# Regrouping the twenty attention heads of block 2 on TensorE

## The chip, the cores and the metric

The kernel runs on 1 core of one Trainium2 chip. The metric is the device time of one launch in microseconds (us). The kernel before takes 1721.68 us, the median of 3 runs (1721.42 to 1724.37).

## The reference, cut to what matters

The reference is two transformer blocks over 256 tokens of width 1024. Block 1 (dilated-window attention, retention, memory attention, a mixture of 32 experts) is not touched. Block 2 has two layers. Each layer is a feed-forward half, a mixer, and another feed-forward half, and the mixer is this:

```python
def _token_mixers(...):            # x: 256 tokens x 1024
    a, b, c, d = split(x @ w_in)   # 2208 columns
    window = softmax(q k^T + ALiBi, with a sink) v        # 4 heads, q/k 64 wide
    mla    = softmax(q k^T / sqrt(96)) v                  # 4 heads, q/k 96 wide, from latents
    axial  = softmax(rope(q) rope(k)^T / 8) v             # 4 heads, q/k 64 wide
    diff   = rms(softmax(q1 k1^T) v - lam * softmax(q2 k2^T) v)   # 4 heads of two halves, q/k 32 wide
    return concat(window, mla, axial, diff) @ w_out
```

(In outline, not in the reference's own lines.) A differential head is thus two softmaxes over the same values; the second is scaled by `lam` and subtracted, and the four results are normalised before the output projection.

## The kernel before, in words

Tokens lie in two tiles of 128 partitions (`NT = 2`). Each softmax is a `Unit` (20 in a layer, `units2`); a differential head is two units with `half` 0 and 1. The order of units is window 0 to 3, differential 4 to 11, axial 12 to 15, MLA 16 to 19. Two units make a pair, and the loops over pairs are called turns here: turn `p` has `a = 2p` and `b = 2p + 1`. Nothing plans the order of the work. Every engine has its own instruction list, written out by hand in `pe_heads` (L2555), `act_heads` (L2600) and `dve_heads` (L2636), and the lists wait for each other on counting semaphores: `sc_ps` (logits in PSUM), `lg_ok` (DVE has read them), `ex_ok` (exponentials done), `pt_ps` and `pt_ok` (transposed, copied to SBUF), `pv_ps` (values done), `o_ok` (output written).

A unit goes through these steps.

- TensorE, logits (`pe_scores`, L2421): q k^T of both token tiles into one of the banks 0, 1 and 6. In the instruction list an f32 matmul is two instructions. Differential q and k have 32 rows, at partition 32 (n mod 4), so a pair uses two of the four 32-row groups of the array.
- VectorE, `logits` (L2645): unit by unit, adds the bias and takes the row maximum (L2656, once for each token tile), or for units without bias only the maximum (L2648).
- ScalarE, `exponentials` (L2613).
- TensorE, `probs_T` (L2573): four transposes into bank 2 or 3.
- ScalarE, `copied` (L2620): bank to SBUF, three buffers in turn.
- TensorE, `values` (L2442): into bank 4 for even and bank 5 for odd units.
- VectorE, `inverse` (L2640) and `output` (L2676, for the second half of a differential head L2664 and L2671).

Between these steps the lists call `between(u)` and `behind(u)`: work of the same layer that the heads of later turns need, hung in where the author placed it. On TensorE, `between` transposes more q and k groups in turn 1 (`group`, L1654), multiplies MLA queries in turn 2 (L1668) and MLA keys and values in turn 3 (L1673), transposes MLA q and k in turns 4 and 5 (L1733), and transposes finished outputs for the output projection in units 14, 17 and 19 (`pe_cat_T`, L1579). All of these write **bank 7**, and each waits until the one before it has been read out of bank 7: by VectorE (`group` L1893; `keys_values` L1904 and L1905; L1931), or by ScalarE (the MLA queries, L1789, in ScalarE's `between`, which comes after `copied(u)`). The three `cat` transposes are read by ScalarE (L1795) and then VectorE (`tail`, L1963).

TensorE's list in a turn before is: `probs_T(a)`, `probs_T(b)`, `between(a)`, `values(a-2)`, `values(b-2)`, `between(b)`, logits of units a+4 and b+4. VectorE's list in a turn is: `inverse`, `logits(a+2)`, `between(a)`, `logits(b+2)`, `behind(a)`, `output(a-2)`, `output(b-2)`, `between(b)`, `behind(b)`.

After the differential heads, VectorE sums squares (L1940 to L1942, `behind(13)`), GpSimd takes the inverse root (L605), VectorE scales (L1945, L1948, `behind(14)`), and only then does GpSimd split the first two chunks of the output projection's weights into a high and a low part (L2057 and L560, 512 columns at a time). TensorE's `pe_out_first` (called as `drain`) needs GpSimd's first chunk, and the second quarter of the projection (in `pe_out`, L1612, after the last `cat` transposes) needs its second. GpSimd also rotates q and k (L1989 to L1994) with scratch in `tmp2`.

## Time and profile before

| | |
|---|---|
| runs | 1721.42, 1721.68, 1724.37 us |
| the profiled execution | 1721.88 us, of which the span of the trace is 1720.1 us |
| TensorE busy | 1570.1 us (91% of the span) |
| VectorE, ScalarE, GpSimd busy | 941.3, 620.2, 222.3 us |
| granted TensorE clock, mean | 0.959 of full speed |
| the twenty heads of layer 0 | about 945 to 996 us in the span |
| the twenty heads of layer 1 | about 1451 to 1502 us in the span |

The page of the profile gives busy times and the chain that ended last. The timeline of one engine lists its instructions in order (start, duration, what, and in brackets how long the engine stood idle before it and what released it). The stretches view gives each engine's busy time and the granted clock between two times. A row of a matmul ends when its result is out, so rows of TensorE overlap; the distance from one start to the next is the time that a group takes.

### The profile page before, as it was taken

The page shows a single profiled execution, that of the slowest core. Times are in us where ns is not written, and L with a number is a line of the kernel's source. Part 1 is how long each engine was busy: PE and PEld are TensorE (multiplying, and loading weights), DVE is VectorE, ACT ScalarE, POOL GpSimd, SP SyncE. Part 2 cuts the span into 40 slices and gives each one's busy share as a digit, 9 for nine tenths or more (in the row PEclk, how much of TensorE's full clock was granted, in tenths as well). Part 3 has the DMA queues.
Part 4 walks back from the last instruction along what each step waited for, and adds up shares of the span by engine and source line. Part 5 has one row for each costly group of instructions (what it writes and reads, how often), then busy time and mean ns, then how long its engine had stood idle before and what let it go on. Part 6 is the DMA issues. An engine that isn't in the chain of part 4 may idle for free.

```text
span 1720.1 us, 29742 instructions
## 1 busy us (share of the span) xinstructions
PE 1570.1 (91%) x11784; PEld 1200.5 (70%) x11793; DVE 941.3 (55%) x1553; ACT 620.2 (36%) x963; POOL 222.3 (13%) x243
## 2 busy tenths in 40 slices
PE   9989999767577677999999999999999999999998
PEld 6778985333233323688888788888888887788887
DVE  5575543111111111577786767777777776677767
ACT  5465431100010010344443743334433444643342
POOL 0232110000000000100015331000110105421001
PEclk9999999888888868899999999999999999999999
DMA  9514579999999999975545155533745445065511
GB/s 395 197 72 153 193 308 407 426 426 426 425 426 426 425 426 426 370 273 183 185 167 210 40 203 202 192 123 136 300 183 187 170 193 196 27 242 191 190 37 50
DMA packets 61111, 421.65 MB, mean 245 GB/s; under 512 B 7024, under 2 KB 16080, under 8 KB 17360
## 3 DMA queue, kind: packets, MB, share of 16 engines
q1 hardware_dynamic: 59280, 409.13, 60.1%
q10 hardware_dynamic: 1728, 11.03, 1.8%
q8 instruction: 79, 1.29, 0.3%
q14 instruction: 24, 0.20, 0.0%
HBM read 419.08 MB, written 1.05 MB: 244 GB/s over the span
## 4 chain that ended last, share of the span: by engine, by line
PE 70%; DMA 10%; SPq 7%; DVE 5%; issue 4%; POOL 2%; ACT 2%; DVEq 0%; POOLq 0%; ACTq 0%
PE bank L1174 17%; PE bank L1225 12%; DMA ring<-in_we 10%; PE bank L1176 9%; PE bank L2276 7%; SPq L2124 6%; PE bank L2205 5%; PE bank L701 3%; PE bank L1588 2%; PE bank L2302 2%; PE bank L675 2%; PE bank L730 2%; PE bank L1195 1%; PE bank L1163 1%; PE bank L720 1%
## 5 line engine op out<-in xcount | busy, mean ns | idle before, releaser
L1174 PE MATMUL bank<-xhl,whu 128*128 128x512 f32 x1280 | 451.9, 396 | 0.0
L1176 PE MATMUL bank<-xhl,wlu 128*128 128x256 f32 x1280 | 357.5, 279 | 0.0
L1174 PEld LDWEIGHTS bank<-xhl,whu 128*128 128x128 f32 x1280 | 240.3, 188 | 57.9
L1176 PEld LDWEIGHTS bank<-xhl,wlu 128*128 128x128 f32 x1280 | 241.1, 188 | 3.3
L997 DVE TENSOR_TENSOR wlu<-ring,whu 128x2048 fp32r<-128x2048 f32 x84 | 192.5, 2292 | 43.9 <-ACT whu L992 43.9
L992 ACT ACTIVATE whu<-ring 128x2048 fp32r (+1 forms) x88 | 167.2, 1903 | 2.7 <-DMA ring<-in_wf 2.7
L997 DVE TENSOR_TENSOR wld<-ring,whd 128x1024 fp32r<-128x1024 f32 x80 | 98.9, 1236 | 113.3 <-ACT whd L992 113.3
L701 PE MATMUL bank<-ring,xg 128*32 128x256 f32 x1424 | 104.5, 433 | 38.1 <-DMA ring<-in_we 38.1
L992 ACT ACTIVATE whd<-ring 128x1024 fp32r (+1 forms) x80 | 84.8, 1061 | 128.5 <-PE bank L1225 128.5
L1297 ACT ACTIVATE sg<-sg 128x256 f32<-128x256 f32 x80 | 33.5, 418 | 265.9 <-DVE sg L1382 265.9
L2276 PE MATMUL bank<-ring_r,xTh 128*128 128x512 f32 x384 | 109.8, 397 | 4.6 <-DVE ring_r L530 2.5
L701 PEld LDWEIGHTS bank<-ring,xg 128*32 128x32 f32 x1424 | 44.3, 120 | 93.7 <-DMA ring<-in_we 65.1
L886 DVE TENSOR_TENSOR hmid<-hact,bank 128x128 f32<-128x128 f32 x32 | 9.2, 287 | 178.7 <-ACT hact L771 178.7
L720 PE MATMUL bank<-ring,hTe 128*32 128x256 f32 x832 | 70.9, 474 | 37.8 <-DMA ring<-in_we 30.3
L1005 POOL TENSOR_TENSOR wlu<-ring,whu 128x512 fp32r<-128x512 f32 x16 | 21.2, 1352 | 568.9 <-DVE wlu L997 447.4
L745 DVE COPY yg<-bank 32x256 f32<-32x256 f32 x64 | 27.2, 424 | 120.0 <-PE bank L720 119.6
L1225 PE MATMUL bank<-whd,hh 128*128 128x512 f32 x288 | 91.2, 398 | 0.0
L1225 PE MATMUL bank<-whd,hl 128*128 128x512 f32 x288 | 91.0, 397 | 0.0
L1225 PE MATMUL bank<-wld,hh 128*128 128x512 f32 x288 | 90.6, 396 | 0.0
L2276 PEld LDWEIGHTS bank<-ring_r,xTh 128*128 128x128 f32 x384 | 71.3, 188 | 22.5 <-issue 3.2
L530 DVE TENSOR_TENSOR ring_r<-ring,ring_r 128x2048 fp32r<-128x2048 f32 x26 | 59.6, 2291 | 49.5 <-ACT ring_r L522 49.5
L1074 POOL TENSOR_TENSOR x<-x,ln 128x512 f32<-128x512 f32 x40 | 55.3, 1395 | 219.7 <-DVE wlu L997 192.6
(404 smaller groups left out, 2739.3 us busy)
## 6 DMA issues: line engine op xcount, KB each, us to landing
ring<-in_we SPq DMA_DIRECT2D x141, 1024.0 KB, 26.8
ring<-in_wf SPq DMA_DIRECT2D x88, 1536.0 KB, 6.5
ring<-in_w SPq DMA_DIRECT2D x52, 1024.0 KB, 5.0
more<-in_we SPq DMA_DIRECT2D x51, 1024.0 KB, 25.7
ring<-in_w SPq DMA_DIRECT2D x32, 256.0 KB, 3.7
ln<-in_ln ACTq DMA_DIRECT2D x6, 1024.0 KB, 5.6
bias<-in_bias ACTq DMA_DIRECT2D x2, 2048.0 KB, 10.2
bias<-in_bias SPq DMA_DIRECT2D x1, 2048.0 KB, 20.0
```

What stands on the lines that cost most here:

```text
L530: ins = eng.tensor_tensor(slot_r[n % SLOTS1][:, part], slot[n % SLOTS1][:, part], high1[n % 2][:, part].bitcast(F32), ALU.subtract)
L701: ins = pe.matmul(bank[4 + e % 2][q * CAP:(q + 1) * CAP, 0:2 * P], xg[:, k, e * CAP:(e + 1) * CAP], w[:, kk, q], start=(k == 0), stop=(k = ...
L720: ins = pe.matmul(bank[6][q * CAP:(q + 1) * CAP, 0:2 * P], hTe[:, e % 2, k * CAP:(k + 1) * CAP], w[:, kk, q], start=(k == 0), stop=(k == 3 ...
L992: act.activation(dst[:], ring[:, bass.ds(ring_tile(t) + first, D if down else 2 * D)], ACT.Copy).then_inc(wh_ok, 1)
L997: eng.tensor_tensor(dst[:], ring[:, bass.ds(ring_tile(t) + first, D if down else 2 * D)], src[:].bitcast(F32), ALU.subtract).then_inc(done, 1)
L1074: ins = pool.tensor_tensor(x[:, i, cols], x[:, i, cols], ln[:, n // 4, cols], (ALU.mult, ALU.add)[n // 4])
L1174: pe.matmul(into[:].rearrange("p (a s) -> p a s", a=2), whu[p][:, cols], xhl[:, :, k], start=(k == 0), stop=False, skip_group_check=True)
L1176: ins = pe.matmul(into[:, 0:S], wlu[p][:, cols], xh[:, k], start=False, stop=(k == KD - 1), skip_group_check=True)
L1225: ins = pe.matmul(bank[2 * i + c][:], v[p][:, tok(i)], w[p][:, c * 512:(c + 1) * 512], start=False, stop=False, skip_group_check=True)
L2124: sp.dma_start(slot[s], src).then_inc(e_land[s], 16)
L2205: ins = pe.matmul(bank[sel + 2 * i + c0 // 512][:, 0:c1 - c0], v[:, k, tok(i)], w[:, kk, c0:c1], start=(k == 0 and m == 0), stop=(k == KD ...
L2276: ins = pe.matmul(bank[banks[2 * i + h]][:], v[:, k, tok(i)], w[:, kk, h * 512:(h + 1) * 512], start=(k == 0 and m == 0), stop=(k == KD - ...
```

## The change

The logits of the eight differential units are issued in two groups of four: units 4 to 7 at the end of turn 0 and 8 to 11 at the end of turn 2, in the four 32-row groups and in banks 1, 6, 0 and 5. Turns 1 and 3 have no logits. Bank 5 is free for that because the values of a pair now go into the two halves of bank 4. TensorE's turn becomes `probs_T(a)`, `probs_T(b)`, `between(a)`, `between(b)`, `values` of the pair a-2, logits if any; the last pair's values come ahead of `drain`. VectorE's turn becomes `inverse` of a pair in one instruction, `logits(a+2)`, `logits(b+2)`, `between(a)`, `between(b)`, `behind(a)`, `output` of the pair, `behind(b)`. The output of a pair is one multiply over both units; for a differential head it is one multiply into a scratch (`halves`, in `tmp2`) and one add. Because that scratch is also GpSimd's, VectorE waits once for the first rotation. The whole diff:

```diff
--- before.py
+++ after.py
@@ -431,10 +431,13 @@
 
         order = [0, 2, 1, 3, *range(4, 12), 12, 14, 13, 15, 16, 17, 18, 19]
         units2 = [units2[n] for n in order]
+        OUT_AT = [(n * 64 if n < 4 else 768 + (n - 4) // 2 * 64 if n < 12 else 512 + (n - 12) * 64 if n < 16
+                   else 256 + (n - 16) * 64) for n in order]
+        halves = tmp2[:, 1024:1280].rearrange("p (u i d) -> p u i d", u=2, i=NT)
 
 
         for us, banks in ((units1[:AH], [0, 1] * (AH // 2)),
-                          (units2, [0, 1, 6] * 6 + [0, 1])):
+                          (units2, [0, 1, 6, 0] + [1, 6, 0, 5] * 4)):
             seen = {}
             for n, b in enumerate(banks):
                 us[n].bank, us[n].after = b, seen.get(b)
@@ -444,6 +447,8 @@
         AHEAD1 = {0: (0, 1), **{u: (u + 1,) for u in range(1, AH - 1)}}
         FIRST2 = (0, 1)
         PAIRS2 = UNITS2 // 2
+        VALUES2 = 4
+        SCORES2 = {0: (4, 5, 6, 7), 2: (8, 9, 10, 11), 4: (12, 13), 5: (14, 15), 6: (16, 17), 7: (18, 19)}
         DIFF_DONE = order.index(11) + 1
 
 
@@ -1964,7 +1969,7 @@
                                                        catTh[:, k].bitcast(F32), ALU.mult, ALU.subtract)
                     ins.then_inc(t_out, 1)
 
-                dve_heads(dve, st, units2, l * UNITS2 + UNITS1, between, behind, evacs[2])
+                dve_heads(dve, st, units2, l * UNITS2 + UNITS1, between, behind, evacs[2], l * 2 + 1)
                 tail(2)
                 dense_low(dve, run, 2)
                 tail(3)
@@ -2432,14 +2437,15 @@
                                        lg[:, u % 2, i, t * P:(t + 1) * P], ident[:])
             ins.then_inc(pt_ps, 1)
 
-        def pe_values(pe, u, n, unit, pT, keep=1):
+        def pe_values(pe, u, n, unit, pT, keep=1, dst=None):
             pe_keep(pe, 4 + u % 2, keep)
             pe.wait_ge(pt_ok, n + 1)
+            dst = bank[4 + u % 2] if dst is None else dst
             rows = 32 if unit.dv <= 64 else P
             for i in range(NT):
                 for t in range(NT):
                     for r in range(0, P, rows):
-                        ins = pe.matmul(bank[4 + u % 2][r:r + rows, i * unit.dv:(i + 1) * unit.dv],
+                        ins = pe.matmul(dst[r:r + rows, i * unit.dv:(i + 1) * unit.dv],
                                         pT[:, t, i * P + r:i * P + r + rows], unit.v[t],
                                         start=(t == 0), stop=(t == NT - 1), skip_group_check=True)
             ins.then_inc(pv_ps, 1)
@@ -2574,9 +2580,11 @@
                                            lg_ring[u % 4][:, i, t * P:(t + 1) * P], ident[:])
                 ins.then_inc(pt_ps, 1)
 
-            def values(u):
-                pe.wait_ge(o_ok, n0 + u - 1)
-                pe_values(pe, u, n0 + u, units[u], pT_ring[u % 3], 0)
+            def values(a):
+                pe.wait_ge(o_ok, n0 + a)
+                for j in range(2):
+                    pe_values(pe, a + j, n0 + a + j, units[a + j], pT_ring[(a + j) % 3], 0,
+                              bank[VALUES2][:, j * P:(j + 1) * P])
 
             pe.wait_ge(ex_ok, n0)
             between(0)
@@ -2587,15 +2595,13 @@
                 probs_T(b)
                 if p:
                     between(a)
+                between(b)
+                if p:
                     values(a - 2)
-                    values(b - 2)
-                between(b)
-                if p + 2 < PAIRS2:
-                    scores((a + 4, b + 4))
-            pe.wait_ge(pt_ok, n0 + UNITS2 - 1)
+                if p in SCORES2:
+                    scores(SCORES2[p])
+            values(UNITS2 - 2)
             drain()
-            values(UNITS2 - 2)
-            values(UNITS2 - 1)
 
         def act_heads(act, units, n0, between, behind):
 
@@ -2633,11 +2639,21 @@
                         exponentials(u + 2)
                     copied(u)
 
-        def dve_heads(dve, st, units, n0, between, behind, after_first):
-
-            def inverse(u):
-                dve.wait_ge(ex_ok, n0 + u + 1)
-                st.then(dve.reciprocal(rden4[:, u % 4], den8[:, u % 8]))
+        def dve_heads(dve, st, units, n0, between, behind, after_first, rotated):
+
+            def pair_out(a):
+                c = min(OUT_AT[a:a + 2])
+                apart = abs(OUT_AT[a + 1] - OUT_AT[a])
+                c0 = c // (2 * apart) * (2 * apart)
+                return cat2[:, :, c0:c0 + 2 * apart].rearrange("p i (u x) -> p u i x", u=2)[:, :, :, c - c0:c - c0 + 64]
+
+            def pair_of(ring, a):
+                n = ring.shape[1]
+                return ring[:, a % n:a % n + 2]
+
+            def inverse(a):
+                dve.wait_ge(ex_ok, n0 + a + 2)
+                st.then(dve.reciprocal(pair_of(rden4, a), pair_of(den8, a)))
 
             def logits(u):
                 unit, n, lg = units[u], n0 + u, lg_ring[u % 4]
@@ -2657,24 +2673,22 @@
                                                    unit.sink if unit.sink is not None else 3e38, ALU.add, ALU.min, nmax4[:, u % 4, i:i + 1])
                 ins.then_inc(lg_ok, 1)
 
-            def output(u):
-                unit, n, b = units[u], n0 + u, u % 2
-                if unit.half == 1:
+            def output(a):
+                first = units[a]
+                factors = pair_of(rden4, a).unsqueeze(3).to_broadcast([P, 2, NT, 64])
+                src = bank[VALUES2][:, 0:2 * P].rearrange("p (u i d) -> p u i d", u=2, i=NT)
+                if first.half is None:
+                    dve.wait_ge(pv_ps, n0 + a + 2)
                     st.sync()
-                    st.then(dve.tensor_scalar(nrd[:, b], rden4[:, u % 4], nlam[:, 0:1], None, ALU.mult))
-                dve.wait_ge(pv_ps, n + 1)
+                    dve.tensor_tensor(pair_out(a), src, factors, ALU.mult).then_inc(o_ok, 2)
+                    return
                 st.sync()
-                src = bank[4 + b][:, 0:NT * unit.dv].rearrange("p (i d) -> p i d", i=NT)
-                if unit.half == 1:
-                    dve.wait_ge(o_ok, n)
-                    for i in range(NT):
-                        ins = dve.scalar_tensor_tensor(unit.out[:, i], src[:, i], nrd[:, b, i:i + 1], unit.out[:, i],
-                                                       ALU.mult, ALU.add)
-                        if i < NT - 1:
-                            st.then(ins)
-                else:
-                    ins = dve.tensor_tensor(unit.out, src, bc(rden4[:, u % 4], unit.dv), ALU.mult)
-                ins.then_inc(o_ok, 1)
+                second = pair_of(rden4, a)[:, 1]
+                st.then(dve.tensor_scalar(second, second, nlam[:, 0:1], None, ALU.mult))
+                dve.wait_ge(pv_ps, n0 + a + 2)
+                st.sync()
+                st.link(dve.tensor_tensor(halves, src, factors, ALU.mult))
+                dve.tensor_tensor(first.out, halves[:, 0], halves[:, 1], ALU.add).then_inc(o_ok, 2)
 
             logits(0)
             after_first()
@@ -2683,24 +2697,20 @@
             logits(2)
             logits(3)
             between(1)
+            dve.wait_ge(rope_ok, rotated)
             for p in range(1, PAIRS2):
                 a, b = 2 * p, 2 * p + 1
                 inverse(a - 2)
-                inverse(b - 2)
                 if p + 1 < PAIRS2:
                     logits(a + 2)
+                    logits(b + 2)
                 between(a)
-                if p + 1 < PAIRS2:
-                    logits(b + 2)
+                between(b)
                 behind(a)
                 output(a - 2)
-                output(b - 2)
-                between(b)
                 behind(b)
             inverse(UNITS2 - 2)
-            inverse(UNITS2 - 1)
             output(UNITS2 - 2)
-            output(UNITS2 - 1)
 
         def ret_rows(h, blk):
             r = 64 * (h % 2)
```

## Rows read from the trace of the kernel before

**Rows 1.** The page, its part on the chain that ended last, by engine.
```profile
PE 70%; DMA 10%; SPq 7%; DVE 5%; issue 4%; POOL 2%; ACT 2%; DVEq 0%; POOLq 0%; ACTq 0%
```

**Rows 2.** Stretches: us, busy (instructions) of PE, PEld, DVE, ACT, POOL, granted clock, DMA.
```profile
951.50:979.10 27.60, 26.83 (x516) 19.28 (x517) 19.55 (x84) 20.04 (x66) 3.78 (x13) 1.00 0.08 32
400.00:500.00 100.00, 69.59 (x746) 34.45 (x736) 13.69 (x41) 9.31 (x29) 0.00 (x0) 0.86 1.01 426
```

**Rows 3.** Timeline of TensorE, turn 1 of layer 0 and the start of turn 2.
```profile
954.02 0.66 PE L2573 MATMUL bank<-ident,lg_d 128*128 128x128 f32 x4 [0.75 <-ACT xT L2620]
954.52 0.60 PE L1654 MATMUL bank<-ident,proj 128*128 128x128 f32 x4
955.05 1.10 PE L2442 MATMUL bank<-proj,xT 128*32 128x64 f32 x64
956.08 0.66 PE L1654 MATMUL bank<-ident,proj 128*128 128x128 f32 x4
956.66 1.13 PE L2421 MATMUL bank<-qkT 32*128 32x256 f32 x8
957.73 1.12 PE L2573 MATMUL bank<-ident,lg 128*128 128x128 f32 x8
```

**Rows 4.** Timeline of TensorE, layer 0: turn 7, start of turn 8, a row of turn 9.
```profile
981.36 0.60 PE L2573 MATMUL bank<-ident,lg_d 128*128 128x128 f32 x4
981.80 0.60 PE L1579 MATMUL bank<-ident,cat 128*128 128x128 f32 x4
982.33 1.10 PE L2442 MATMUL bank<-proj,xT 128*32 128x64 f32 x64
983.36 1.99 PE L2421 MATMUL bank<-qkT 96*128 96x256 f32 x8
985.19 1.04 PE L2573 MATMUL bank<-ident,lg 128*128 128x128 f32 x8
...
988.65 0.66 PE L2573 MATMUL bank<-ident,lg_d 128*128 128x128 f32 x4 [0.36 <-ACT pT_c L2620]
```

**Rows 5.** Timeline of VectorE, layer 0: logits, reads of bank 7, tails.
```profile
952.24 0.07 DVE L2656 DVE_READ_ACCUMULATOR2_ANT small<- 128x1 f32 x1
...
955.15 0.69 DVE L1893 TENSOR_SCALAR qkT<-bank 128x512 f32<-128x512 f32 x1 [0.96 <-PE bank L1654]
...
965.65 0.42 DVE L1904 COPY km<-bank 128x256 f32<-128x256 f32 x1 [1.12 <-PE bank L1673]
...
968.79 0.42 DVE L2656 CUSTOM_DVE_ANT_0 lg_c<-bank,bias 128x256 f32<-128x256 f32 x1
...
969.49 0.08 DVE L2656 DVE_READ_ACCUMULATOR2_ANT small<- 128x1 f32 x1
...
986.17 0.87 DVE L1963 SCALAR_TENSOR_TENSOR xo<-bank,colw,catTh 128x256 fp32r<-128x256 f32 x2
...
989.35 0.88 DVE L1963 SCALAR_TENSOR_TENSOR xhl<-bank,colw,catTh 128x256 fp32r<-128x256 f32 x2 [1.60 <-ACT catTh L1795]
```

**Rows 6.** Timeline of ScalarE, layer 0: copy of the transposes, MLA queries, exponentials.
```profile
959.64 0.57 ACT L2620 ACTIVATE xT<-bank 128x512 f32<-128x512 f32 x1
960.18 0.49 ACT L1789 ACTIVATE qm<-bank 128x384 f32<-128x384 f32 x1
960.57 0.50 ACT L2613 ACTIVATE lg_d<-lg_d,small 128x256 f32<-128x256 f32 x1
```

**Rows 7.** Timeline of GpSimd, layer 0: first and last group of the weight split.
```profile
984.36 2.28 POOL L2057 CAST high<-ring 128x512 fp32r<-128x512 f32 x4 [1.25 <-DVE cat L1948]
...
994.01 5.02 POOL L560 TENSOR_TENSOR ring_r<-ring,high 128x512 fp32r<-128x512 f32 x4
```

**Rows 8.** Timeline of TensorE, layer 0: start of the drain, start of the second quarter.
```profile
991.85 0.70 PE L1588 MATMUL bank<-high,catTh 128*128 128x512 f32 x2 [0.84 <-POOL ring_r L560]
...
999.18 0.70 PE L1588 MATMUL bank<-high,catTh 128*128 128x512 f32 x2
```

**Rows 9.** Timeline of TensorE, layer 1: start of the drain.
```profile
1497.72 0.70 PE L1588 MATMUL bank<-high,catTh 128*128 128x512 f32 x2 [0.85 <-POOL ring_r L560]
```

## The prediction

> **What bounds the kernel now.** I read the chain that ended last by engine, then the stretch of block 2's heads, then the timelines there. TensorE holds 70% of the chain [rows 1], and where the heads run it is busy 26.83 of 27.60 us at the full clock while VectorE and ScalarE are busy about 20 [rows 2]. TensorE's list hardly waits: in turn 1 each group follows the last one's start by its own length, and the one idle stretch, 0.75, is a ScalarE copy [rows 3]. What to see is how that comes about. The transposes at 954.52 write bank 7, VectorE reads it from 955.15 to 955.84 [rows 5], and the next writer of bank 7 starts at 956.08, after 1.03 of values [rows 3]: the values are the cover of the read. A second chain meets TensorE at the drain, which waits 0.84 for GpSimd's weight split [rows 8]; its last group ends at 999.03 [rows 7], 0.15 before the second quarter of the projection starts [rows 8]. So the end of the stage hangs on TensorE's list and, through the last differential output, on GpSimd. Layer 1 repeats layer 0 (drain wait 0.85) [rows 9].
>
> **The parts, layer 0.** Prices first. Logits of two units in two row groups take 1.07 (956.66 to 957.73) [rows 3]; two MLA units, which cannot share the array, 1.83 [rows 4]. Values of a pair take 1.03. Four transposes take 0.44 before other transposes and 0.53 before work of another tile shape [rows 4]. A hand-over of bank 7 through VectorE takes 1.32 from the transposes' start to the read's end (954.52 to 955.84) [rows 3, 5] and an estimated 0.06 back to TensorE; less the transposes' own 0.5, TensorE waits 0.9 where nothing stands between.
>
> *Turn 0, four units' logits.* In four row groups, 16 instructions. The trace has no such group: if all four stream together it takes 1.07, as two do now; if only two do, 2.14. I take 1.1, nearest the row of two groups. The group must wait for bank 0, so for VectorE's logits of unit 3, read at 952.31 [rows 5]; it ends at 953.5, the transposes of unit 2 at 953.9, and those of unit 3 start at 954.02 as before, since ScalarE's copy releases them [rows 3]. Cost 0; the 0.75 idle covers it. If two stream together it is 0.65 late. The Trainium skill, "TensorE: Matmul & The Clock Gate", section "Measured speedup vs the span model", gives 3.07 times for four row tiles; by it the group would take 4 x 0.92 / 3.07 = 1.2, and the sum would be at most 0.2 a layer more.
>
> *Turn 1.* The logits of units 6 and 7 go: -1.07. `between(3)` now stands right behind `between(2)`: wait +0.9, the values no longer cover it. With a few hundredths for fewer changes of tile shape: **-0.25**.
>
> *Turn 2.* Logits of four units at its end for 1.1 instead of two for 1.07. The second MLA queries need bank 7, which ScalarE reads after `exponentials(6)` and `copied(4)`. Counted from the turn's start, VectorE needs 0.45 for the output of pair 0 (estimate from the 0.42 of a 128x256 read of PSUM [rows 5]), 0.15 for the inverse (estimate; two small instructions) and 0.8 for unit 6's logits (0.70 a unit, 968.79 to 969.49, and 0.1 to ScalarE [rows 5]); then two exponentials of 0.50, a copy of 0.54 and the queries' copy of 0.49 [rows 6]: 3.5. TensorE arrives after the transposes and queries at about 2.35 (0.95 and 1.4, estimates: it passes them without idling today). Wait and group: **+1.15**.
>
> *Turn 3.* -1.07 for the logits that moved; the MLA keys and values hand bank 7 over through two VectorE copies (0.42 each, overlapping [rows 5]): +0.9. **-0.15**.
>
> *Turn 4.* The wait is longer. VectorE reads both units' logits before it reads bank 7, and starts them only when the output of pair 4 is done, although four units' logits have lain ready since turn 2. From the turn's start: output 0.75 (a multiply of 0.42 and an add, estimated 0.3), inverse 0.15, logits 1.4, the read 0.69, back 0.06: 3.05. TensorE is there at 1.4. **+1.65**.
>
> *Turn 5.* The logits are early enough here; a plain hand-over, **+0.85**.
>
> *Turns 6 and 7* have nothing behind each other in bank 7: 0. The output of pair 10 as multiply and add is 0.15 slower than the two halves now. GpSimd's chain starts 3.4 late (3.25 from TensorE, 0.15 from this).
>
> *Turn 8.* `between(17)` needs VectorE's first tail out of bank 7. It starts 0.98 after the turn does (985.19 to 986.17) and takes 0.87 [rows 4, 5]; the values that now cover it come later. TensorE is there at 0.97: **+0.95**.
>
> *Turn 9.* `between(19)` needs the second tail, which even now starts only after a 1.60 wait for ScalarE [rows 5]: +1.05. The last values use the bank of the values just before them and wait for that output: +0.5. Against this, the last values ahead of the drain fill its 0.84 [rows 8], the 0.36 on a ScalarE copy goes [rows 4], and three changes of tile shape at 0.09 go. **+0.05**.
>
> Sum: -0.25 + 1.15 - 0.15 + 1.65 + 0.85 + 0.95 + 0.05 = **+4.25 a layer**. At the second quarter GpSimd is 3.4 late, TensorE 4.25, so TensorE decides. Inverses of a pair in one instruction save VectorE about 0.1 a turn, counted in the estimates. VectorE's wait for the rotation costs 0: TensorE needs the same rotation for the transposes at 954.52, so it is over by then; were it late, at most the 1.6 from VectorE's arrival (about 952.9) to there. No DMA moves; later work shifts as a whole. Two layers: +8.5 on the profiled execution's 1721.88 (span 1720.1 and 1.78 around it), 1730.4; the median of the runs lies 0.2 below it: **1730.2**.
>
> Bounds. Hand-overs: between 0.7 (the read alone) and 0.9, at eight waits down to -1.6 a layer. Turn 4's extra: 0 if the logits get in earlier, -0.8. Logits groups: 0 to +1.5. So from +1.85 to +5.75 a layer, 1725.4 to 1733.2.
>
> **The rivals.** *Faster, 8%.* TensorE's own sum decides, because bank 7 is read by the time TensorE comes for it. Then only the two logits groups count, -2.14 a layer up to the last differential output, +0.15 there; GpSimd's chain, on which the second quarter waits today, moves by -2.0. Two layers: 1717.7. It decides from the point where a hand-over takes no longer than the transposes' own 0.5; against it stands the 1.32 [rows 3, 5]. For it speaks the change of tile shape, at 0.09 each: one a turn goes, six up to there, 1716.6. The Trainium skill, "TensorEngine Tiling (Array Packing)", section "Key Properties", says such a change drains TensorE; the 0.09 agrees, and it is too small to pay for a wait of 0.9.
>
> *No change, 13%.* Hand-overs at their lower bound, turn 4 without its extra, and the tile changes in full (0.4): +1.4 a layer, 1724.5. For it: VectorE is idle 30% of the stretch [rows 2]; against it, its list is in order, and the idle time lies ahead of TensorE's results.
>
> *The four row groups do not stream together (the change doesn't do what it says), 14%.* +0.65 in turn 0 and +0.85 in turn 2: 1733.2. For it: 16 loads of weights have to be hidden instead of 8. Against: two groups do share well, 1.07 against 1.83 [rows 3, 4].
>
> *The clock falls, 6%.* TensorE would be busy about 85% of the stage. It holds 1.00 at 97%, and 0.86 is granted where it is busy 70% [rows 2]. At 0.86 some 45 us of matmuls a layer would take 7 more, part of it in the new waits: up to 1744.
>
> **How the numbers follow.** A measurement of this kernel tells about 0.2%, 3.4 us, from no change: the line of no change ends at 1725.1. The forecast has 59%. Faster 8%; same 13%; slower 59 + 14 + 6 = 79%. The range takes in the forecast with its bounds, no change at 1724.5 and the unpacked logits, somewhat beyond: 1723.8 to 1734.5, and leaves out the faster case and the clock, 14%.
>
> **What would show it.** In the profile after, the four-unit logits should be 16 instructions in about 1.1 with the transposes of unit 3 still near 954; TensorE should stand idle 0.9 before `between(3)` and `between(11)` with the read of bank 7 as releaser, about 1.7 before `between(9)`, and about 1 before the second and third `cat` transposes; the drain should not wait for GpSimd, and the second quarter should start about 4 us later in the layer. It is wrong if `between(b)` follows `between(a)` without idle time, or if the four-unit group takes 2 us, or if the second quarter waits for GpSimd.

## The result, and the profile after

The changed kernel takes 1734.4 us (median of 4 runs, 1732.8 to 1735.4) against 1722.0 before (1721.4 to 1724.4): ratio 1.0069, interval 1.0057 to 1.0081, so slower by 12.4 us. The profiled execution took 1734.27, its span 1732.5.

The page's chain of waits adds up to some 14% only in this trace, so it decides nothing here:

```profile
PE 12%; POOL 1%; issue 1%; DVE 0%; ACT 0%; POOLq 0%; DVEq 0%; ACTq 0%
```

The stretch of the heads, the same one as in [rows 2] (columns as there), shows where the loss begins: TensorE is busy 21.58 of 27.60 instead of 26.83, at the same full clock. The work has not become dearer, it is waited for.

```profile
951.50:979.10 27.60, 21.58 (x380) 15.31 (x381) 17.76 (x70) 18.61 (x60) 5.21 (x18) 1.00 0.12 51
```

What it waits for stands in TensorE's timeline of layer 0 (line numbers are those of the changed kernel, 5 or 6 more than before in this part). These are the rows with an idle time, the row behind the first group of four units' logits, the drain's first, and the second quarter of layer 1:

```profile
953.97 1.15 PE L2426 MATMUL bank<-qkT 32*128 32x256 f32 x16 [1.04 <-DVE small L2672]
955.05 0.66 PE L2579 MATMUL bank<-ident,lg_c 128*128 128x128 f32 x4
...
957.41 0.66 PE L1659 MATMUL bank<-ident,proj 128*128 128x128 f32 x4 [0.79 <-DVE qkT L1898]
...
962.43 1.56 PE L1673 MATMUL bank<-ring,cT 128*128 128x384 f32 x4 [1.02 <-ACT qm L1794]
...
968.82 1.12 PE L1678 MATMUL bank<-ring,cT 128*128 128x512 f32 x2 [0.85 <-DVE vm L1910]
...
973.96 0.64 PE L1738 MATMUL bank<-ident,km 128*96 128x128 f32 x4 [1.52 <-DVE qkT L1936]
...
978.94 0.64 PE L1738 MATMUL bank<-ident,km 128*96 128x128 f32 x4 [0.78 <-DVE qkT L1936]
...
991.75 0.63 PE L1584 MATMUL bank<-ident,cat 128*128 128x128 f32 x4 [0.80 <-DVE xo L1968]
...
995.47 0.63 PE L1584 MATMUL bank<-ident,cat 128*128 128x128 f32 x4 [1.04 <-DVE xhl L1968]
...
997.73 1.45 PE L2448 MATMUL bank<-vm,xT 128*32 128x64 f32 x64 [0.60 <-DVE cat L2683]
999.11 0.72 PE L1593 MATMUL bank<-high,catTh 128*128 128x512 f32 x2
...
1006.14 0.71 PE L1593 MATMUL bank<-high,catTh 128*128 128x512 f32 x2 [0.76 <-POOL ring_r L565]
...
1517.44 0.71 PE L1593 MATMUL bank<-high,catTh 128*128 128x512 f32 x2 [1.08 <-POOL ring_r L565]
```

To be seen: the second transposes or projections of turns 1 to 5 (957.41, 962.43, 968.82, 973.96, 978.94) and the second and third `cat` transposes (991.75, 995.47) all wait for the reader of bank 7. None of these seven rows waited for it before. The last values (997.73) wait for VectorE's output of the pair ahead, and the 1.04 in front of the four units' logits (953.97) takes the place of the 0.75 of [rows 3]. The drain at 999.11 no longer waits for GpSimd, as it did in [rows 8], but the second quarter at 1006.14 now does, 0.76, and in layer 1 (1517.44) 1.08.

GpSimd's timeline says why:

```profile
989.26 2.28 POOL L2062 CAST high<-ring 128x512 fp32r<-128x512 f32 x4 [1.25 <-DVE cat L1953]
...
996.56 2.27 POOL L2062 CAST high<-ring 128x512 fp32r<-128x512 f32 x4
998.91 7.08 POOL L565 TENSOR_TENSOR ring_r<-ring,high 128x512 fp32r<-128x512 f32 x4
```

Its first group starts at 989.26, 3.4 later in the layer than in [rows 7] (the heads of this execution start 1.51 later). But its last group took 7.08, not 5.02. In that stretch VectorE subtracts the third chunk of the same weights, which before came only at the end of it. VectorE's and ScalarE's timelines:

```profile
1001.23 2.38 DVE L565 TENSOR_TENSOR ring_r<-ring,high 128x2048 fp32r<-128x2048 f32 x1 [0.74 <-ACT high L554]
```

```profile
999.28 1.92 ACT L554 ACTIVATE high<-ring 128x2048 fp32r<-128x2048 f32 x1 [1.14 <-POOL high L2062]
```

In its list that rounding waits for GpSimd's second rounding (over at 998.83) and for the last values (over at 999.18). ScalarE starts it at 999.28, and VectorE follows at 1001.23, in the middle of GpSimd's last group. Before, ScalarE waited 4.13 us for the last values, which stood behind the first part of the drain; VectorE came at 997.97, when GpSimd had 1.06 left (end of the last group in [rows 7]):

```profile
996.01 1.93 ACT L549 ACTIVATE high<-ring 128x2048 fp32r<-128x2048 f32 x1 [4.13 <-PE bank L2442]
```

```profile
997.97 3.21 DVE L560 TENSOR_TENSOR ring_r<-ring,high 128x2048 fp32r<-128x2048 f32 x1 [0.93 <-ACT high L549]
```

**Where the 12.4 lie.** From the first transposes of the heads to the second quarter a layer takes 61.54 and 61.53 instead of 56.09 and 56.10, together 10.9. The part between the layers (449.77 and 449.78) and the end (215.06 and 215.04) are unchanged. The last 1.5 lie ahead of the heads, where no kernel here differs from before: the heads started at 942.3 to 944.6 in the profiled executions of this study, at 943.09 in before and 944.60 in after. So of two kernels' times about 1 to 2 us say nothing; I compare below by the distance from the heads' start to the second quarter, called D (before 56.1, after 61.5), and by the runs' medians beside it.

### The profile page after: what moved, and what is told of

The parts are those of the page before. It is cut to its first block and busy times, and to the rows that moved or that the text cites. A ratio compares the mean times of both kernels' runs of the same rounds, so it can differ in the third digit from the quotient of the medians.

```text
span 1732.5 us, 29679 instructions
## 1 busy us (share of the span) xinstructions
PE 1566.0 (90%) x11793; PEld 1197.5 (69%) x11793; DVE 938.7 (54%) x1513; ACT 620.1 (36%) x963; POOL 226.5 (13%) x243
## 3 DMA queue, kind: packets, MB, share of 16 engines
HBM read 419.08 MB, written 1.05 MB: 243 GB/s over the span
```

## The experiments

Theory A: the order `between(a); between(b)` makes the loss, as the hand-over of bank 7 stands bare. Theory B: something else in the change does (the shared banks, the outputs of a pair). Theory C: GpSimd's longer last group is the third chunk's subtraction on VectorE falling into it.

**The values between the transposes again.** TensorE's and VectorE's lists, over the changed kernel:

```diff
                 probs_T(b)
                 if p:
                     between(a)
-                between(b)
-                if p:
                     values(a - 2)
+                between(b)
...
                 between(a)
-                between(b)
                 behind(a)
                 output(a - 2)
+                between(b)
                 behind(b)
```

> The changed kernel with the order of a turn put back: TensorE runs the pair's values between the two writers of bank 7, and VectorE reads the second one after the output. Four-unit logits, values in one bank and the last values ahead of the drain stay. Theory A (the waits for bank 7 made it slower): the five waits of turns 1 to 5 (0.79, 1.02, 0.85, 1.52 and 0.78 us after the change) go, but for some 0.5 in turn 4, and so do those of turns 8 and 9; the two logits groups that went now count, about -2.1 a layer; turn 8 starts about 1.5 us earlier in the layer than in the kernel before. If GpSimd's last group of the weight split still takes 7.1 instead of 5.0 us, the second quarter starts about 0.7 late all the same: 1721 to 1724 us. Theory B (the four-unit group, or one bank for the values, costs): most of the loss stays, over 1729 us.

1727.07 (1725.3 to 1727.5), ratio 1.0026 [1.0016, 1.0037]. The five waits for bank 7 in turns 1 to 5 shrink to one of 0.36, and the third `cat` transposes come 53.9 and 53.4 after the heads' start; before, it was 55.6. So A holds for TensorE, to which the rest of the change is worth about 2 us a layer. Yet D is 57.1, 1.0 more than before: TensorE gains 2 and then stands before GpSimd's last group, here 7.05 (it waits 2.56 in layer 0 and 3.08 in layer 1; the latter's rows stand in the last section). The time missed the expected 1721 to 1724: GpSimd costs 1.0 a layer where 0.7 was counted, and a fall of the clock in layer 1 another 1.5 (last section).

**VectorE's subtraction held back.** The changed kernel with a wait, so that VectorE subtracts the third chunk only when GpSimd is done with the second:

```diff
                 tail(2)
+                dve.wait_ge(dlp_ok, run.low_p + 2)
                 dense_low(dve, run, 2)
```

> The changed kernel, and VectorE starts the low part of the projection's third weight chunk only when GpSimd has split the second one. Theory C (GpSimd is slowed because VectorE's 2.4 us subtraction now falls into its last group): that group takes 5.0 instead of 7.1 us again, the second quarter no longer waits for GpSimd and starts 0.8 to 1.1 us earlier a layer: 1732 to 1733 us. Theory D (GpSimd is slowed by something else, TensorE's or ScalarE's traffic): the group stays at 7.1 us, 1734.4 us.

1730.62 (1730.0 to 1730.8), ratio 1.0048 [1.0034, 1.0061]. GpSimd's last group is back at 5.05 and the second quarter waits for nobody; D is 60.55 and 60.18, 0.99 and 1.35 less than in after. ScalarE's rounding still falls into that group (997.29 to 999.21), so it is VectorE's subtraction that lengthened it. Theory C holds and theory D (other traffic) is out; by the distance D, which leaves out where the heads start, the price is 2.3 us in two layers. The time fell by more, 3.8, and below the expected 1732 to 1733: the heads of the profiled execution started 2.0 earlier than in after.

```profile
996.94 5.05 POOL L565 TENSOR_TENSOR ring_r<-ring,high 128x512 fp32r<-128x512 f32 x4
```

**Both edits together.**

> The first two edits together: values between the two writers of bank 7, and VectorE's third chunk after GpSimd's second. By theories A and C nothing is left of what made the changed kernel slow: the second quarter starts 1.2 to 1.5 us a layer earlier than in the kernel before, 1718.5 to 1719.5 us. By theory D the same as the first edit alone, 1721 to 1724 us; by theory B over 1729 us.

1719.96 (1718.9 to 1722.7), ratio 0.9989 [0.998, 0.9998]: a little faster than before. D is 55.1, a microsecond under before, where 1.2 to 1.5 were expected, and what ends it is GpSimd, now undisturbed:

```profile
982.55 2.29 POOL L2063 CAST high<-ring 128x512 fp32r<-128x512 f32 x4 [1.25 <-DVE cat L1953]
...
992.23 5.04 POOL L565 TENSOR_TENSOR ring_r<-ring,high 128x512 fp32r<-128x512 f32 x4
```

Three rows of TensorE that still wait, for a copy of ScalarE, for VectorE's read of bank 7 in turn 4, and for GpSimd at the second quarter:

```profile
956.74 0.66 PE L2580 MATMUL bank<-ident,lg 128*128 128x128 f32 x4 [0.34 <-ACT xT L2626]
...
969.14 0.64 PE L1738 MATMUL bank<-ident,km 128*96 128x128 f32 x4 [0.36 <-DVE qkT L1936]
...
997.41 0.70 PE L1593 MATMUL bank<-high,catTh 128*128 128x512 f32 x2 [0.61 <-POOL ring_r L565]
```

**The order alone, over the kernel before**: `between(b)` right behind `between(a)`, nothing else of the change.

```diff
                 if p:
                     between(a)
+                between(b)
+                if p:
                     values(a - 2)
                     values(b - 2)
-                between(b)
```

(VectorE's list likewise.)

> The kernel before with one part of the change alone: the second writer of bank 7 directly behind the first, the values after both, on TensorE and in VectorE's list. Logits in twos and values in two banks as before. Theory A: waits of about 0.9 in turns 1, 3, 4 and 5, 1.1 in turn 2, and about 1 in turns 8 and 9, without the two logits groups saved: 4 to 6 us a layer, 1731 to 1734 us, as slow as the whole change. Theory B: 1722 us.

1731.42 (1730.2 to 1733.6), ratio 1.0053 [1.004, 1.0067]. D is 60.66, 4.57 over before. Rows of its TensorE, to be held beside [rows 3]:

```profile
956.91 0.66 PE L1654 MATMUL bank<-ident,proj 128*128 128x128 f32 x4 [0.78 <-DVE qkT L1893]
...
979.39 0.64 PE L1733 MATMUL bank<-ident,km 128*96 128x128 f32 x4 [0.78 <-DVE qkT L1931]
...
995.92 0.63 PE L1579 MATMUL bank<-ident,cat 128*128 128x128 f32 x4 [1.04 <-DVE xhl L1963]
```

One exchange of two calls in a list costs as much as all of the change's TensorE part (4.46 and 4.08, D without the hold-up by GpSimd). So B is out as the main cause.

**VectorE's read of bank 7 ahead of the logits, in turn 4 alone** (`if p == 4: between(a)` ahead of the two `logits`).

> The kernel after, with one edit on VectorE: in turn 4 alone it reads bank 7 (turn 4's first transposes) ahead of the two logits of turn 6 instead of behind them. Theory D (the 1.52 us wait ahead of the second transposes of turn 4 is long because two logits reductions of 0.69 each stand ahead of VectorE's read): the wait falls to about 0.8, TensorE gains 0.7 a layer, the logits of turn 6 come 0.7 later and ScalarE had that slack (its exponentials are needed a turn later); the second quarter, which waits for GpSimd's last piece, gains the 0.7 as well, because GpSimd starts from VectorE's scaling two turns later: 1732.5 to 1733.5. Rival (the late logits are needed as early as they come): 1734 to 1735.

1733.93 (1733.2 to 1734.8), ratio 1.0071 [1.0054, 1.0088]; D 61.4, 0.1 less than in after. (The logits in question are those whose probabilities turn 5 transposes.) The wait in turn 4 falls to 0.78 as theory D of this run says, but the gain is taken back at once, by a copy of ScalarE that comes late behind the late logits:

```profile
972.32 0.64 PE L1738 MATMUL bank<-ident,km 128*96 128x128 f32 x4 [0.78 <-DVE qkT L1936]
...
976.08 0.66 PE L2579 MATMUL bank<-ident,lg_d 128*128 128x128 f32 x4 [0.42 <-ACT xT L2626]
```

The time lies between the two bands expected. By D the rival was right: there was no slack behind VectorE in turn 4, whose list is the limit there in either order.

**The logits in twos, over the changed kernel.**

```diff
-        SCORES2 = {0: (4, 5, 6, 7), 2: (8, 9, 10, 11), 4: (12, 13), 5: (14, 15), 6: (16, 17), 7: (18, 19)}
+        SCORES2 = {p: (2 * p + 4, 2 * p + 5) for p in range(PAIRS2 - 2)}
```

> The kernel after with the logits matmuls of the differential heads in twos again (a group of two behind every turn, in turns 0 to 3 two a turn and not four every other turn), everything else as in after. Theory E (four row groups do stream together: one group of four takes 1.08 start to start, as one of two does, so the merge saves a whole group in turns 1 and 3, and costs some of it back in turn 4, where more logits stand ahead of VectorE's read): TensorE loses 1.08 twice a layer and gets 0.7 back, 1.4 a layer, so 1736.5 to 1738. Rival (the merge is worth nothing, as the groups would be hidden by the waits behind the two transposes anyway): 1734 to 1735.

1736.0 (1734.5 to 1737.2), ratio 1.0084 [1.0067, 1.0101]; D 62.5, 0.94 more than after. TensorE's timeline gives the account by turns, each counted at its first write of bank 7 and from the heads' start: in turn 1 the two kernels stand equal (11.42 in after, 11.43 here), at turn 2 this one is 1.07 late, at turn 3 0.62, at turn 4 1.68, at turn 5 0.94:

```profile
953.81 0.66 PE L2579 MATMUL bank<-ident,lg_d 128*128 128x128 f32 x4 [0.75 <-ACT xT L2626]
...
961.34 1.56 PE L1673 MATMUL bank<-ring,cT 128*128 128x384 f32 x4 [0.58 <-ACT qm L1794]
...
973.18 0.65 PE L1738 MATMUL bank<-ident,km 128*96 128x128 f32 x4 [0.78 <-DVE qkT L1936]
```

So the merge saves 1.07 twice and gives back 0.45 at ScalarE's copy (wait 0.58 here, 1.02 in after) and 0.74 behind VectorE's logits (0.78 and 1.52). The four-unit group in turn 0 is free: it stands where two units waited 0.75 for ScalarE. Theory E expected 1.4; it left out the 0.45.

**The last values behind the drain again**, over the changed kernel.

```diff
-            values(UNITS2 - 2)
+            pe.wait_ge(pt_ok, n0 + UNITS2 - 1)
             drain()
+            values(UNITS2 - 2)
```

> The kernel after with the last pair's values behind the drain's output projections again, as in the kernel before, and nothing else. Theory C (the values ahead of the drain let ScalarE round the third chunk earlier, so that VectorE's subtraction of it falls into GpSimd's last one, which then takes 7.1 instead of 5.0 and holds the second quarter by 0.8 to 1.1): GpSimd's last group is back at 5.0 to 5.2, the second quarter waits for GpSimd by at most 0.2, and its start comes 1.0 a layer earlier: 1731.5 to 1733. Rival F (the place of these values only moves TensorE's own work, of which the sum stays the same): the second quarter as late as in after, 1734 to 1735.

1728.97 (1728.4 to 1730.8), ratio 1.0044 [1.0027, 1.006]; D 59.7, 1.8 less than in after, where C alone expected 1.0. GpSimd's last group is 5.04, so F is out. The time lies below the expected 1731.5 to 1733, as the heads of this profiled execution started 1.9 earlier than in after. What is left beside C's 0.99 and 1.35 is 0.82 and 0.46, most of it the values' own wait for the output before them (0.60 at 997.73 in after), which the drain now covers. In layer 0 the profile also shows TensorE standing in the middle of these values (997.73 takes 1.45, in layer 1 1.10) and puts it down to "issue"; why stays open. So the place of these values was worth 3.6 us in two layers, C's share in it, the largest single item after the order of the transposes.

**Both edits, with the logits in twos.**

> The kernel with values between the two transposes and VectorE's third subtraction held back (the one at 1719.96), now with the logits in twos again. Theory E (a group of four saves a whole group of 1.08 wherever nothing else waits): two groups a layer more, 2.1 a layer on TensorE and on GpSimd's start alike: 1723 to 1725. Rival (with the values between, the saved groups are eaten by waits): 1720 to 1721.

1722.30 (1722.0 to 1725.1), ratio 1.0003 [0.9993, 1.0012]; D 56.30, 1.22 more than with fours. A miss: E expected 2.1. Again TensorE's turns give the account: with twos it is as early at turn 1 (counted as above), 0.66 late at turn 2, 1.72 at turn 4 and 1.25 at turn 5. Of each 1.07 saved some 0.4 to 0.5 is given back, as TensorE then runs into a copy of ScalarE (956.74 of the kernel with both edits, above) and into VectorE's read in turn 4 (969.14).

**GpSimd's split earlier**, over both edits: the first chunk's rounding ahead of the inverse roots, and no wait for VectorE's scaling of the differential outputs.

```diff
-                pool.wait_ge(var_ok, l * VAR2 + (VAR1 + 4))
-                inverse_root(pool, rsq[:, :, 0:4])
                 run = run2(l, 1)
-                pool.wait_ge(t_src, l * 2 + 4)
                 pool.wait_ge(t_ps, tb + 15)
...
                     ins.then_inc(dh_ok, 1)
+                    if c == 0:
+                        pool.wait_ge(var_ok, l * VAR2 + (VAR1 + 4))
+                        inverse_root(pool, rsq[:, :, 0:4])
                     dense_low(pool, run, c, 512)
```

> The kernel with values between and VectorE's third subtraction held back (the one at 1719.96), with one edit on GpSimd: the rounding of the first chunk goes ahead of the inverse roots and without the wait for VectorE's scaling, its subtraction behind them. Theory G (with the first two edits the second quarter waits for GpSimd alone, by 0.61 and 1.06, and TensorE's own work would have it 0.6 to 1.1 earlier): GpSimd ends about 3 earlier, the second quarter no longer waits for it, 1.7 less over two layers: 1718 to 1718.8. Rival H (GpSimd's work beside VectorE's scaling and its reads of banks slows VectorE, and the chain to the second transposes of the output grows by what the wait gave): 1719.5 to 1721.

1724.40 (1723.0 to 1726.2), ratio 1.0015 [1.0005, 1.0024]: 4.4 worse than without (by D 2.3 and 1.4 in the two layers, the former with a fall of the clock, last section). G was right that the second quarter then waits for nobody, but the time missed both bands: H was right that VectorE's scaling is slowed, and it had the size, 1719.5 to 1721, too small. GpSimd's subtraction now runs from 981.57 to 986.9, over VectorE's scaling, and VectorE's three instructions there go from 0.23 and 0.89 to 1.23 and 2.86:

```profile
981.64 1.23 DVE L1950 TENSOR_SCALAR small<-small,row 128x8 f32<-128x8 f32 x1 [0.52 <-POOL small L610]
982.90 2.86 DVE L1953 TENSOR_TENSOR cat<-cat,small 128x256 f32<-128x256 f32 x2
985.68 0.41 DVE L2683 TENSOR_TENSOR cat<-bank,small 128x256 f32<-128x256 f32 x1
```

```profile
986.15 0.65 PE L2449 MATMUL bank<-proj,pT_c 128*32 128x64 f32 x32 [1.61 <-DVE cat L2683]
...
988.28 1.09 PE L1584 MATMUL bank<-ident,cat 128*128 128x128 f32 x4 [1.03 <-DVE xo L1968]
```

The next row, 985.68, which reads a bank, keeps its 0.41. TensorE waits 1.61 and 1.03 for what VectorE is late with.

**The same without the hold on VectorE's third subtraction.**

> As the run before it (values between, GpSimd's rounding early), but VectorE's third subtraction is not held back. Theory C says the collision of the two subtractions is a matter of when they run: GpSimd starts its last group 3 earlier, about 990.5, and VectorE's subtraction came at 994.7 without a hold, so they share at most 1 us; GpSimd's last group takes 5.0 to 6.2 and the second quarter does not wait for it: 1718 to 1719. Rival (GpSimd's group is slowed whenever VectorE works, not by that subtraction): its last group takes over 6.5 again and the time is above 1720.

1724.29 (1723.1 to 1725.9), ratio 1.0013 [1.0003, 1.0023]. The time misses for the reason just shown; on the point in question theory C is right: GpSimd's last group takes 4.98 without a hold, because it is over before VectorE comes.

**The same edit on GpSimd, over the kernel before.**

> The kernel before, with the same edit on GpSimd alone (the first chunk's rounding ahead of the inverse roots, without the wait for VectorE's scaling). In before the drain waits 0.84 for GpSimd's first subtraction, and nothing else waits for GpSimd. Theory: that wait goes, and the second quarter follows 0.5 to 0.84 earlier a layer, unless VectorE's own work takes the wait's place: 1720.3 to 1721.2. Rival (the wait was cover for something else): 1721.8 to 1722.5.

1726.46 (1725.8 to 1728.6), ratio 1.0023 [1.0014, 1.0033], both expectations missed: the drain no longer waits, but VectorE's scaling is slowed here too, from 0.89 to 2.85.

```profile
983.51 1.23 DVE L1945 TENSOR_SCALAR small<-small,row 128x8 f32<-128x8 f32 x1 [0.46 <-POOL small L605]
984.78 2.85 DVE L1948 TENSOR_TENSOR cat<-cat,small 128x256 f32<-128x256 f32 x2
```

**The rounding early, the subtraction waiting again.** Over both edits, the diff of GpSimd's split above with one line more, `pool.wait_ge(t_src, l * 2 + 4)` behind the inverse roots.

> The kernel with values between and VectorE's third subtraction held back (the one at 1719.96), with GpSimd's rounding of the first chunk ahead of the inverse roots as in e9_split_early, but its subtraction waiting for VectorE's scaling again. Theory I (what slowed VectorE in e9_split_early was GpSimd's subtraction beside the scaling, 0.23 and 0.89 becoming 1.23 and 2.86, and not the rounding, beside which VectorE's rows kept their 0.69 and 1.29): the scaling is back at 0.89, GpSimd's chain ends 2.3 earlier than in e3_both, and the second quarter no longer waits: 0.6 and 1.06 less in the two layers, 1718 to 1718.6. Rival (the early rounding itself costs VectorE or ScalarE time, or the second rounding waits for the values' end): 1719.5 or more.

1717.89 (1717.6 to 1719.9), ratio 0.9975 [0.9966, 0.9984]: the best of all, 4 us under before. D is 54.51 and 53.79. Beside GpSimd's rounding at 974.63 VectorE's rows keep their times, the scaling is back at 0.23 and 0.88, and the second quarter follows the third `cat` transposes without a wait:

```profile
974.63 2.40 POOL L2060 CAST high<-ring 128x512 fp32r<-128x512 f32 x4 [10.31 <-PE bank L1738]
...
983.22 4.97 POOL L565 TENSOR_TENSOR ring_r<-ring,high 128x512 fp32r<-128x512 f32 x4 [1.26 <-DVE cat L1953]
...
990.51 5.03 POOL L565 TENSOR_TENSOR ring_r<-ring,high 128x512 fp32r<-128x512 f32 x4
```

```profile
981.99 0.23 DVE L1950 TENSOR_SCALAR small<-small,row 128x8 f32<-128x8 f32 x1 [0.52 <-POOL small L610]
982.26 0.88 DVE L1953 TENSOR_TENSOR cat<-cat,small 128x256 f32<-128x256 f32 x2
```

```profile
997.14 0.60 PE L1584 MATMUL bank<-ident,cat 128*128 128x128 f32 x4
997.49 0.71 PE L1593 MATMUL bank<-high,catTh 128*128 128x512 f32 x2
```

The kernel before with this last form of GpSimd's edit was not run, so how much of the 4 us it could have had without the change stays open.

## Why the prediction was right or wrong

The sign and TensorE's account held, the size fell at the upper end of the range (forecast 1730.2, measured 1734.4). Of the 3.9 by which the profiled execution exceeds the 1730.4 forecast for it, 2.34 come from one step that failed, and 1.51 lie ahead of the heads, which no edit touches. That the time stayed inside the range, by 0.1, is partly luck.

- **Turns 1 to 5.** Lateness at the start of the next turn, against before, in layer 0: -0.21, +0.86, +0.71, +2.30, +3.12; the terms added up to -0.25, +0.90, +0.75, +2.40, +3.25. Every hand-over has its row, 0.78 to 0.85 where 0.9 was put, 1.02 in turn 2 where ScalarE's list was counted out, and 1.52 in turn 4, where the term held 1.65. The order alone, in the kernel before, costs 4.57 a layer, so the cause is shown, not only its size.
- **Turn 4's cause** was half right. VectorE's logits do stand ahead of the read, but reading first only moves the wait to turn 5. The extra is VectorE's whole list there, not its order.
- **The four row groups** stream together: 1.08 from 953.97 to 955.05. The prediction took 1.1. Unit 3's transposes came where they did before (955.54 less the 1.51 is 954.03; 954.02 before), so turn 0 was indeed free. The estimate from the Trainium skill, "TensorE: Matmul & The Clock Gate", section "Measured speedup vs the span model", was 1.2; the measured 1.08 is less, and the measurement decides.
- **Turns 8 and 9.** Waits of 0.80, 1.04 and 0.60 stand where 0.95, 1.05 and 0.5 were put. TensorE's own loss up to the second quarter, taken where GpSimd does not hold it (VectorE's subtraction held back), is 4.46 and 4.08; the sum was 4.25. That they meet so closely is partly luck: the hand-overs in the bank were put some 0.1 too long, and the last values ahead of the drain, thought to be repaid by its 0.84, cost 0.82 and 0.46. With them put back behind it the drain did not wait for GpSimd either, so there was nothing to fill.
- **The step that failed** is "At the second quarter GpSimd is 3.4 late, TensorE 4.25, so TensorE decides." The 3.4 was right (3.39), but it was carried from the first group of GpSimd to the last as if the group's length were fixed. The change took the last values from behind the drain, ScalarE's rounding behind them came free, and VectorE's subtraction moved into GpSimd's. The group took 7.08 instead of 5.02 and held the second quarter: 0.99 and 1.35 a layer, shown by taking the overlap away in two ways (the hold, and the values back behind the drain). The prediction named a second quarter that waits for GpSimd among the things that would prove it wrong, and this is what happened. The prediction priced that place of the values as a gain, as filling the drain's 0.84.
- The sum: 8.54 on TensorE (8.5 predicted), 2.34 through GpSimd (0 predicted), 1.51 ahead of the heads that no edit touches: 12.39 of the span's 12.4. Taken apart by the edits, D grows by 4.57 a layer through the order and by 1.81 through the place of the last values, and the merge of the logits takes 0.94 off: 5.44 together, of 5.45 and 5.43 measured. As far as the edits add up (each was made over one kernel only), nothing is left for the shared bank and the outputs of a pair.
- **The rivals.** The faster one was refuted in this order. The other order gives half of what it counted: with both edits GpSimd's first group comes 1.05 earlier in the layer than before, where it had 2.0, and the time is 1719.96 against its 1717.7. The 1717.89 with GpSimd's rounding early lies there by another edit. Four units do share the array, and the clock stayed at 1.00 in the heads of after, so those two are out.

## What to carry to other kernels

Where one bank is handed from TensorE to another engine and back, the work that stands between the two writes is what hides the reader; moving it away to shorten a list costs the whole hand-over, here 0.8 to 1.5 us at each of seven places, more than the merged instructions save. When work is moved ahead, follow each instruction that it sets free, on the other engines too: a chain that ended 0.15 us ahead of need was pushed past it by a neighbour that became early. A wait that looks needless, such as GpSimd's for VectorE's scaling, may be what keeps two engines out of each other's way, and can be tried piece by piece: here the rounding could go early and the subtraction could not.

## What the runs showed of the hardware

**VectorE and GpSimd hold each other up when both have two operands in SBUF.** A VectorE subtraction of 128x2048 that falls into GpSimd's group of four lengthens it from 5.0 to 7.1, nearly the 2.3 that VectorE's takes alone; the other way round, that subtraction took 3.21 in the kernel before, where it met the last 1.06 of GpSimd's group, and two scalings of 0.44 took 1.43 each beside GpSimd's subtraction, whose pieces take 1.25. VectorE's rows that read a bank kept their 0.41. GpSimd's rounding, of one operand, left the VectorE rows beside it as they were too, but none that began beside it took two large operands from SBUF, so that pairing was not seen. The Trainium skill, "SBUF — State Buffer", section "SBUF: two separate sides", says that the two engines share one pair of ports under a lock which whoever comes first keeps for a whole instruction; the traces agree with it in both directions.

**The granted clock fell behind idle stretches, but not always.** In the kernel with the values between, layer 1's second quarter waited 3.08 for GpSimd, and the clock then stood at 0.50, the 1.2 GHz level, with matmuls of 1.05 a pair instead of 0.63:

```profile
1506.92 0.70 PE L1593 MATMUL bank<-high,catTh 128*128 128x512 f32 x2 [3.08 <-POOL ring_r L565]
...
1508.14 1.05 PE L1593 MATMUL bank<-high,xhl 128*128 128x512 f32 x2
```

```profile
1508.00:1511.00 3.00, 3.00 (x8) 2.32 (x8) 3.00 (x2) 3.00 (x3) 0.00 (x0) 0.50 0.24 100
1511.00:1514.00 3.00, 3.00 (x14) 2.40 (x14) 0.12 (x1) 0.06 (x1) 2.80 (x3) 0.99 0.00 0
```

That alone cost 1.5 (the end of the span took 216.58 instead of 215.06). In layer 0 the same wait was 2.56 and the clock stayed at 1.00. With GpSimd's split early, waits of 1.61 and 1.03 in layer 0 were followed by 0.52, and waits of 1.60 and 1.03 in layer 1 by 1.00 (D was 57.36 and 56.48), so what decides between them is not settled by these runs. The stretches of layer 0, and the one around the second wait of layer 1:

```profile
984.00:988.00 4.00, 1.64 (x68) 1.24 (x68) 3.96 (x8) 1.40 (x6) 3.54 (x5) 1.00 0.00 0
988.00:990.00 2.00, 1.72 (x8) 1.75 (x9) 0.55 (x3) 2.00 (x8) 1.92 (x4) 0.52 0.00 0
990.00:992.00 2.00, 2.00 (x62) 1.67 (x64) 0.88 (x2) 0.91 (x3) 2.00 (x2) 0.63 0.04 8
992.00:994.00 2.00, 1.97 (x93) 1.55 (x81) 0.51 (x2) 1.44 (x3) 2.00 (x3) 1.00 0.11 16
...
1494.00:1500.00 6.00, 4.52 (x167) 3.68 (x159) 3.08 (x9) 5.36 (x16) 5.47 (x8) 1.00 0.01 3
```
